# One-hot rows from small tensor-scalar operations, and staged weights read from SBUF in the first dense rounds

## The chip, the cores and the metric

The kernel runs on all 8 cores of one Trainium2 chip. The cores share nothing: each works on 2048 of the 16384 tokens (two sequences of 8192, four cores to a sequence). The metric is the device time of the slowest core in microseconds (us); less is better.

## What is computed

One layer of an encoder: a mixing stage (a gated linear recurrence beside chunked attention), cross-attention into 256 memory tokens, and a PEER layer, which is where most of the time goes and where the change lies:

```python
q = (h @ w_query).reshape(B, S, PEER_HEADS, 2, PEER_KEY_DIM)
sc = jnp.einsum('bshpk,hpnk->bshpn', q, sub_keys)        # 8 heads, 2 x 128 keys
v1, i1 = lax.top_k(sc[..., 0, :], 16)
v2, i2 = lax.top_k(sc[..., 1, :], 16)
cand = v1[..., :, None] + v2[..., None, :]               # 256 pairs per head
top_s, pos = lax.top_k(cand, 16)                         # idx = i1 * 128 + i2 of the 16 best
g = jax.nn.softmax(top_s)
act = jax.nn.gelu(jnp.einsum('td,tkd->tk', xt, expert_u[it]))
out = jnp.einsum('tk,tkd->td', g * act, expert_v[it])    # 8 x 16 of 16384 experts per token
```

The result is added to x, and a final RMSNorm follows.

## The kernel before, in words

The kernel doesn't gather experts. It computes all 16384 for every token and weights them with a matrix W[expert, token] that is zero but for the 128 chosen ones. The experts are a square of 128 by 128: i1 picks a row of it, i2 a column.

**Groups and slots.** A core's 2048 tokens are 16 tiles of 128 (NTILE), in 4 groups G of 512 tokens (NG). For each group the dense part runs 128 slots n (NS), one per expert row; 4 x 128 = 512 slots in all. In slot n (`slot`, one function per engine, in `stage_cdef`):
- TensorE makes ps_pA = ut . hf, eight matmuls of 512 columns (128 experts against 512 tokens). The weights ut come by SP in pairs of slots (`load_u`).
- ScalarE takes the gelu into ge (L1639).
- VectorE multiplies ge by the weights of this expert row into gw (L1925). The weights come from wsl, which holds 8 slots (a round R): wsl is loaded from wd_d in HBM by SP (`load_w`, L1359), and its 8 parts "a" are blocks of 64 tokens.
- TensorE, 8 slots behind, makes ps_pO = gw . vt, eight matmuls of 512 columns, and VectorE adds that to acc (L1908). vt is loaded per round (`load_v`).

**Building W.** While group G is in its dense part, the steps s = 0 to 127 of the next group run between the slots' own work (`fill`, `step`): scores (TensorE, steps 3 and later), selection of the 16 best (VectorE, `select`, 19 steps per tile from step 7), four "turns" that transpose each tile's chosen i1, i2 and gate so that they lie along the free dimension (sel3 to ps to sl, L1618 on ScalarE), and from step 85 on 32 one-hot steps k (`e_step`: 85 to 117, with a gap of one at 101). Step k serves 16 tokens. VectorE's `onehots` writes, in three operations over [128, 4, 128, 4] elements, rig = (iota == i1 column) (L1872), ohj = (iota == i2 column) (L1873) and rig = rig * gate (L1875). The last dimension holds 4 tokens, so one token's 128 values are 4 elements apart. One step later TensorE makes for each of the 16 tokens a matmul of ohj and rig, 128 by 128 with contraction over the 128 choices (L1489), four tokens to a bank of ps_pX, and ScalarE copies each bank into Wst (L1630). Wst has two buffers of 64 tokens; after every 4 steps POOL stores one to wd_d (`store_w`, L1413). Each slot of TensorE is: ps_pA, half of a one-hot step, ps_pO, the other half. VectorE's is: the sum into acc, the step's own work, the product into gw.

**Group 0.** Its steps have no dense part to stand in. They run in the cross-attention loop (i = 0 to 17, L1560 on for TensorE, L1677 on for ScalarE, L1947 on for VectorE): from i = 4 on each iteration takes 2 + 2 + 3 + 2 steps (`de.go`), on TensorE, ScalarE and VectorE alike, and `de.finish` does what is left. Then every engine waits for the last Wst and what it needs (`before_dense`), and the slots begin.

**Queues.** SP issues the loads and x stores of the cross-attention, ut, vt, gfin and wsl in one order. Ahead of slot 0: three `load_u`, the last hh_d store, `load_v(0)`, `load_v(1)`, a wait for all x stores, gfin, then `load_w(0)`, which waits until all eight stores of group 0's W are in wd_d. POOL issues casts of the expert tables to bf16 copies in HBM (`cast_rows`, L172, 128 in all: in the stages ahead, at steps s % 5 in (0, 2) of group 0, and in dense group 0 at every third slot until all are done), the W stores, after step 127 hf of group 1 (`load_h(1)`) and the first acc, and later each group's acc and y.

**Memory.** wsl, gw, acc, gfin share the region of the cross-attention's tiles (xt and others), wsl[0] and wsl[1] lying over xt. The selection's scratch (sc, sc2, rep, cand, tv and others) lies over the two Wst buffers.

## Time and profile before

| | us |
|---|---|
| median of 3 runs | 3498.92 |
| lowest, highest | 3495.3, 3747.3 |
| the profiled execution | 3496.8 |
| its span, from the first to the last instruction, on the slowest core | 3495.2 |
| spans of its 8 cores | 3478.4 to 3495.2 |

The profile is of the slowest core of one execution. Engines: PE is TensorE's matmuls, PEld its weight loads, DVE VectorE, ACT ScalarE, POOL GpSimd, SPq the DMA queue of SP. "Busy" is the time in which at least one instruction of the engine runs, "mean ns" the time of one from start to end; ends of neighbours can overlap, so equal operations in a row can start closer together than they last. PEclk is TensorE's granted clock as a share of 2.4 GHz. In a timeline a row is a run of equal instructions: start, time from the first's start to the last's end, engine, line, operation, tiles, count, and in brackets the idle time ahead of it and what ended that. In a window row, after its length, stand the busy time of each engine with the number of its instructions, PEclk, the busy share of the DMA engines and GB/s.

### The profile page before, as it was taken

The numbers are of one execution on the slowest core, as the hardware profiler recorded it, in microseconds if no ns is written. First come the engines' busy times: TensorE is split into PE (matmuls) and PEld (weight loads), VectorE is DVE, ScalarE is ACT, GpSimd is POOL, SyncE is SP. The second block draws the span as 40 slices with busy tenths as digits, with TensorE's granted clock in tenths as the row PEclk, the third lists the DMA queues.
The fourth block names the chain that finished last, engine by engine and source line by source line (L and its number), as shares of the span: only waits on it lengthen the run. The fifth ranks groups of instructions, "written<-read, shape, count | busy, mean of one in ns | idle before, by whom it ended". The sixth has DMA issues, their size and how long they took to land.

```text
span 3495.2 us, 52577 instructions; the slowest of 8 cores (3478.4 to 3495.2 us)
## 1 busy us (share of the span) xinstructions
PE 2997.4 (86%) x15304; PEld 1497.5 (43%) x15560; DVE 2245.6 (64%) x6253; ACT 1358.3 (39%) x2294; POOL 129.1 (4%) x252
## 2 busy tenths in 40 slices
PE   5775987886765464899999999999999999999999
PEld 2232433443432242344465444466444456544444
...
GB/s 122 85 115 21 81 44 110 123 144 141 94 140 120 136 157 220 193 220 213 185 223 211 236 150 175 175 193 223 228 191 155 169 193 221 224 226 201 195 187 127
DMA packets 172101, 573.63 MB, mean 164 GB/s; under 512 B 11824, under 2 KB 77744, under 8 KB 163504
## 3 DMA queue, kind: packets, MB, share of 16 engines
...
q8 instruction: 135, 2.21, 0.3%
...
## 4 chain that ended last, share of the span: by engine, by line
PE 66%; DVE 16%; issue 8%; DMA 5%; ACT 4%; DVEq 1%; SPq 0%; ACTq 0%; POOL 0%; POOLq 0%
PE ps_pO L157 23%; PE ps_pA L157 22%; PE ps_pX L1489 6%; PE ps_ppr L157 3%; PE ps_pX L157 2%; PE ps_bpX L157 2%; DMA sb_wsl<-wd_d 2%; PE ps_opr L157 2%; DVE sb_eq L1843 1%; DVE sb_eq L1840 1%; DVE sb_eq L1836 1%; PE ps_bpT L944 1%; PE ps_mpr L157 1%; PE ps_cpS L157 1%; PE ps_cpO L157 1%
## 5 line engine op out<-in xcount | busy, mean ns | idle before, releaser
L157 PE MATMUL ps_pA<-sb_hf,sb_ut 128*128 128x512 bf16 x4096 | 974.8, 381 | 12.6 <-ACT sb_ge L1639 10.1
L157 PE MATMUL ps_pO<-sb_vt,sb_gw 128*128 128x512 bf16 x3922 | 950.7, 381 | 39.1 <-DVE sb_gw L1925 15.7
L1639 ACT ACTIVATE sb_ge<-ps_pA 128x512 bf16<-128x512 f32 x512 | 305.5, 597 | 1248.4 <-PE ps_pA L157 1139.4
L157 PEld LDWEIGHTS ps_pO<-sb_vt,sb_gw 128*128 128x128 bf16 x4096 | 403.8, 99 | 495.0 <-issue 42.0
L157 PEld LDWEIGHTS ps_pA<-sb_hf,sb_ut 128*128 128x128 bf16 x4096 | 405.6, 99 | 479.9 <-issue 23.8
L1908 DVE TENSOR_TENSOR sb_acc<-ps_pO,sb_acc 128x512 f32<-128x512 f32 x512 | 354.0, 691 | 332.4 <-PE ps_pO L157 308.4
L1925 DVE TENSOR_TENSOR sb_gw<-sb_ge,sb_wsl 128x512 bf16<-128x512 bf16 x512 | 216.4, 423 | 404.6 <-ACT sb_ge L1639 313.3
L1630 ACT ACTIVATE sb_Wst<-ps_pX 128x512 bf16<-128x512 f32 x512 | 277.8, 596 | 208.9 <-PE ps_pX L1489 208.7
L1489 PE MATMUL ps_pX<-sb_rig,sb_ohj 128*128 128x128 bf16 x2048 | 283.3, 295 | 46.6 <-ACT sb_Wst L1630 24.1
L1489 PEld LDWEIGHTS ps_pX<-sb_rig,sb_ohj 128*128 128x128 bf16 x2048 | 226.3, 117 | 110.1 <-issue 61.1
L1872 DVE TENSOR_TENSOR sb_rig<-sb_iota,sb_sl 128x2048 bf16<-128x2048 bf16 x128 | 156.5, 1223 | 14.3 <-PE ps_pX L1489 14.3
L157 PE MATMUL ps_pX<-sb_wS,sb_hf 128*128 128x512 bf16 x495 | 125.9, 398 | 36.9 <-DMA sb_hf<-hh_d 35.5
L1873 DVE TENSOR_TENSOR sb_ohj<-sb_iota,sb_sl 128x2048 bf16<-128x2048 bf16 x128 | 156.1, 1220 | 0.0
L1875 DVE TENSOR_TENSOR sb_rig<-sb_rig,sb_sl 128x2048 bf16<-128x2048 bf16 x128 | 156.1, 1220 | 0.0
L992 ACT ACTIVATE sb_bP<-sb_bSn,sb_bnm 128x640 bf16<-128x640 f32 x128 | 105.6, 825 | 102.7 <-DVE sb_bnm L1028 101.8
L1028 DVE CUSTOM_DVE_ANT_0 sb_bSn<-ps_bpS,sb_abias 128x640 f32<-128x640 f32 x128 | 104.5, 820 | 32.2 <-PE ps_bpS L937 19.1
L157 PE MATMUL ps_ppr<-sb_xTp,sb_wA 128*128 128x512 bf16 x378 | 97.3, 416 | 3.4 <-DVE sb_dg L477 2.7
L157 PEld LDWEIGHTS ps_pX<-sb_wS,sb_hf 128*128 128x128 bf16 x512 | 51.9, 102 | 99.5 <-issue 46.4
L315 PE MATMUL ps_ppr<-sb_pxc,sb_gbd 128*128 128x512 bf16 x93 | 31.1, 465 | 58.0 <-ACT sb_pxc L394 57.9
L1064 DVE TENSOR_TENSOR sb_bxt<-ps_bpX,sb_bxt 128x512 f32<-128x512 f32 x32 | 22.1, 692 | 75.4 <-PE ps_bpX L157 68.6
L934 PE MATMUL ps_bpS<-sb_kT,sb_qT 64*128 64x512 bf16 x128 | 56.8, 444 | 15.4 <-DMA sb_bhm<-hmask 8.6
L1748 DVE FIND_INDEX8 sb_ti<-sb_tv,sb_sc 128x8 uint16<-128x128 f32 x256 | 68.1, 295 | 0.0
...
## 6 DMA issues: line engine op xcount, KB each, us to landing
sb_ut<-ub SPq DMA_DIRECT2D x256, 512.0 KB, 4.5
...
```

The costliest lines, as they stand in the source:

```text
L157: m = pe.matmul(out_ap, lhsT=l, rhs=r, start=(i == 0), stop=(i == n - 1))
L992: act.activation(out=Pm[g % 4][:], in_=Sn[g % 2][:], func=AF.Exp, bias=nm[t % 2][:, h:h + 1], scale=-1.0, accum_out=rs[t % 2][:, h:h + 1]) ...
L1028: dve.tensor_tensor_reduce(out=Sn[g % 2][:], in0=pS[g % 2][:, 0:640], in1=abias[:, h, :], op0=ALU.add, op1=ALU.min, scale=-1.0, scalar=1e3 ...
L1489: m = pe.matmul(p[:, t * 128:(t + 1) * 128], lhsT=ohj[k % 2][:, j, :, t], rhs=rig[k % 2][:, j, :, t], start=True, stop=True)
L1630: act.activation(out=Wst[H % 2][:, :, t0:t0 + 4], in_=bank(used["E", k, j])[:].rearrange("p (t i) -> p i t", t=4), func=AF.Copy).then_inc( ...
L1639: act.activation(out=ge[n % 2][:], in_=pA[n % 3][:], func=AF.Gelu_apprx_tanh).then_inc(S["ge"], 1)
L1748: then(dve.max_index(out=ti[:, o, 0:8], in_max=tv[:, o, 0:8], in_values=sc[:, o, :]))
L1872: dve.tensor_tensor(out=rig[i][:], in0=iv, in1=col(0), op=ALU.is_equal).then_inc(S["oh"], 1)
L1873: dve.tensor_tensor(out=ohj[i][:], in0=iv, in1=col(1), op=ALU.is_equal).then_inc(S["oh"], 1)
L1875: dve.tensor_tensor(out=rig[i][:], in0=rig[i][:], in1=col(2), op=ALU.mult).then_inc(S["oh"], 1)
L1908: dve.tensor_tensor(out=xa, in0=pO[m % 2][:], in1=xa, op=ALU.add).then_inc(S["add"], 1)
L1925: dve.tensor_tensor(out=gw[R % 2][:, i, :].rearrange("p (a t) -> p a t", a=8), in0=ge[n % 2][:].rearrange("p (a t) -> p a t", a=8), in1=ws ...
```

## The change

- `onehots` writes each token's row by itself, contiguous: rig and ohj become [128, 16, 128]. For each of the 16 tokens of a step one tensor_scalar compares iota128 with the i1 column and multiplies by the gate column (two [128, 1] f32 operands, from sl and slg), and one compares it with the i2 column. The matmuls of the step read contiguous rows and wait for one quarter of the step at a time. sl and the new slg are f32 and are filled by two copies per turn.
- Round 0 of the dense part takes its last two parts (a = 6, 7) from the two Wst buffers in SBUF, round 1 its last one (a = 7), with small products of their own; `load_first_w` loads the other 6 and 7 parts of wsl as soon as their stores have landed, and both rounds are loaded ahead of slot 0. sc and sc2 change places, so that Wst[0]'s first rows stay whole longer.
- gfin moves; its wait stands at its first use.
- On POOL, `load_h(1)` is issued at step 64 and the first acc at step 116, and no cast is issued from step 112 to the dense part.
- `de.go(i, 3)` becomes `de.go(i, 2)` on all three engines: 8 steps per iteration, 112 in the loop, 16 behind it.

```diff
@@ -90,7 +90,7 @@
     ident_d = dt_in("ident", [128, 128])
-    iota4_d = dt_in("iota4", [128, 512])
+    iota128_d = dt_in("iota128", [128, 128])
     iota16_d = dt_in("iota16", [128, 256])
@@ -1193,11 +1193,11 @@
             junk = LO.take("junk", [128, D], BF16)
-            FB = Arena(nc, base, [(72, 127)])
+            FB = Arena(nc, base, [(72, 124.5)])
+            gfin = FB.take("gfin", [128, D], F32)
             wsl = FB.take_n("wsl", [128, 8, 8, 64], BF16, 2)
...
             acc = FB.take("acc", [128, 4, D], F32)
-            gfin = FB.take("gfin", [128, D], F32)
             fst = FB.take_n("fst", [128, 4], F32, 2)
@@ -1205,14 +1205,16 @@
             Wst = HI.take_n("Wst", [128, 128, 64], BF16, 2)
-            ohj = HI.take_n("ohj", [128, 4, 128, 4], BF16, 2)
-            rig = HI.take_n("rig", [128, 4, 128, 4], BF16, 2)
-            sl = HI.take("sl", [128, 3, 512], BF16)
-            iota4 = HI.take("iota4", [128, 128, 4], BF16)
+            ohj = HI.take_n("ohj", [128, 16, 128], BF16, 2)
+            rig = HI.take_n("rig", [128, 16, 128], BF16, 2)
+            sl = HI.take("sl", [128, 2, 512], F32)
+            iota128 = HI.take("iota128", [128, 128], BF16)
             iota16 = HI.take("iota16", [128, 16, 16], BF16)
 
+            slg = Arena(nc, base, [(124.5, 127)]).take("slg", [128, 512], F32)
+
             NX = 5
-            CT = Arena(nc, base, [(72, 127)])
+            CT = Arena(nc, base, [(72, 124.5)])
             xt = CT.take_n("cxt", [128, D], F32, NX)
@@ -1229,8 +1231,8 @@
             DA = Arena(nc, base, [(w0, w0 + 16)])
+            sc2 = DA.take("sc2", [128, 16, 128], F32)
             sc = DA.take("sc", [128, 16, 128], F32)
-            sc2 = DA.take("sc2", [128, 16, 128], F32)
             DB = Arena(nc, base, [(w1, w1 + 16)])
@@ -1348,6 +1350,14 @@
                         sp.dma_start(out=ut[c % 3][:].rearrange("p a c e -> p (a c e)"), in_=ub_v[c % 64]).then_inc(S["ut%d" % (c % 3)], 16)
+
+                    def load_first_w(R, n_in, x_slots):
+                        for i in range(2):
+                            sp.wait_ge(S["wd%d" % i], 16 * ((n_in + 1 - i) // 2))
+                        for i in x_slots:
+                            sp.wait_ge(S["cxb%d" % i], 32 * len(range(i, NTILE, NX)))
+                        sp.wait_ge(S["cx_s2"], NTILE)
+                        sp.dma_start(out=wsl[R][:, 0:n_in], in_=wd_v[0, :, 0:n_in, 8 * R:8 * R + 8, :]).then_inc(S["wl%d" % R], 16)
 
@@ -1386,17 +1396,15 @@
                     load_v(1)
-                    for t in range(NX):
-                        sp.wait_ge(S["cxb%d" % t], 32 * len(range(t, NTILE, NX)))
+                    load_first_w(0, 6, (1, 2))
+                    load_first_w(1, 7, (3, 4))
+                    sp.wait_ge(S["cxb0"], 32 * len(range(0, NTILE, NX)))
                     sp.dma_start(out=gfin[:], in_=gfin_d[:, :]).then_inc(S["gfin_in"], 16)
-                    for c in range(0):
-                        load_u(c)
-                    load_w(0)
                     for n in range(N):
...
                         R = n // 8 + 1
-                        if n % 8 == (7 if R % 16 == 0 else 1) and R < N // 8:
+                        if n % 8 == (7 if R % 16 == 0 else 1) and 2 <= R < N // 8:
                             load_w(R)
@@ -1418,20 +1426,24 @@
                     pool.dma_start(out=iota16[:], in_=iota16_d.rearrange("p (a b) -> p a b", a=16)).then_inc(S["io_in"], 16)
-                    pool.dma_start(out=iota4[:], in_=iota4_d.rearrange("p (a b) -> p a b", a=128)).then_inc(S["io_in"], 16)
+                    pool.dma_start(out=iota128[:], in_=iota128_d[:, :]).then_inc(S["io_in"], 16)
                     for s in range(NS):
-                        if s % 5 in (0, 2):
+                        if s == 64:
+                            for i in range(2):
+                                pool.wait_ge(S["chs%d" % i], 32)
+                            load_h(1)
+                        if s == 116:
+                            for i in range(2):
+                                pool.wait_ge(S["chs%d" % i], 16 * 6)
+                            for t in range(NX):
+                                pool.wait_ge(S["cxb%d" % t], 32 * len(range(t, NTILE, NX)))
+                            for t in range(4):
+                                pool.dma_start(out=acc[:, t, :], in_=x2_d[t]).then_inc(S["yx%d" % t], 16)
+                        if s % 5 in (0, 2) and s < 112:
                             if 8 <= s < 84:
...
                         step(0, s)
-                    for i in range(2):
-                        pool.wait_ge(S["chs%d" % i], 16 * 6)
-                    load_h(1)
-                    for t in range(NX):
-                        pool.wait_ge(S["cxb%d" % t], 32 * len(range(t, NTILE, NX)))
-                    for t in range(4):
-                        pool.dma_start(out=acc[:, t, :], in_=x2_d[t]).then_inc(S["yx%d" % t], 16)
                     for n in range(N + 14):
@@ -1482,11 +1494,11 @@
                             k = 32 * G + e_step[s - 1]
-                            pe.wait_ge(S["oh"], 3 * k + 3)
                             for j in (0, 1) if half == 0 else (2, 3):
                                 p = ring(("E", k, j))
+                                pe.wait_ge(S["oh"], 4 * k + j + 1)
                                 for t in range(4):
-                                    m = pe.matmul(p[:, t * 128:(t + 1) * 128], lhsT=ohj[k % 2][:, j, :, t], rhs=rig[k % 2][:, j, :, t],
+                                    m = pe.matmul(p[:, t * 128:(t + 1) * 128], lhsT=ohj[k % 2][:, 4 * j + t, :], rhs=rig[k % 2][:, 4 * j + t, :],
                                                   start=True, stop=True)
@@ -1574,7 +1586,7 @@
                             turn("T2", i, lambda c, i=i: Pn[i % 2][:, c // 2, c % 2 * 128:c % 2 * 128 + 128], "cT2", "cPn", 4 * i + 4)
-                        de.go(i, 3)
+                        de.go(i, 2)
                         if i < 4:
@@ -1613,10 +1625,10 @@
                             if turn_at(s) == 0 and G >= 1:
-                                act.wait_ge(S["oh"], 96 * G)
+                                act.wait_ge(S["oh"], 128 * G)
                             c0 = turn_at(s) * 128
-                            act.activation(out=sl[:, :, c0:c0 + 128], in_=bank(used["tn", T])[:, 0:384].rearrange("p (a b) -> p a b", a=3),
-                                           func=AF.Copy).then_inc(S["slc"], 1)
+                            act.activation(out=sl[:, :, c0:c0 + 128], in_=bank(used["tn", T])[:, 0:256].rearrange("p (a b) -> p a b", a=2), func=AF.Copy)
+                            act.activation(out=slg[:, c0:c0 + 128], in_=bank(used["tn", T])[:, 256:384], func=AF.Copy).then_inc(S["slc"], 1)
                         if s - 1 in e_step:
@@ -1704,7 +1716,7 @@
                             act.activation(out=PT[i % 2][:], in_=in_small("T2", i)[:], func=AF.Copy).then_inc(S["c2e"], 1)
-                        de.go(i, 3)
+                        de.go(i, 2)
                         if i < 4:
@@ -1858,21 +1870,19 @@
                         i = K % 2
-                        iv = iota4[:].unsqueeze(1).to_broadcast([128, 4, 128, 4])
-
-                        def col(w):
-                            return sl[:, w, 16 * k:16 * k + 16].rearrange("p (q t) -> p q t", q=4).unsqueeze(2).to_broadcast([128, 4, 128, 4])
-
                         if k == 0:
...
                             dve.wait_ge(S["pw"], 4 * (K - 1))
-                        dve.tensor_tensor(out=rig[i][:], in0=iv, in1=col(0), op=ALU.is_equal).then_inc(S["oh"], 1)
-                        dve.tensor_tensor(out=ohj[i][:], in0=iv, in1=col(1), op=ALU.is_equal).then_inc(S["oh"], 1)
-                        dve.wait_ge(S["oh"], 3 * K + 1)
-                        dve.tensor_tensor(out=rig[i][:], in0=rig[i][:], in1=col(2), op=ALU.mult).then_inc(S["oh"], 1)
+                        for t in range(16):
+                            q = 16 * k + t
+                            dve.tensor_scalar(out=rig[i][:, t, :], in0=iota128[:], scalar1=sl[:, 0, q:q + 1], scalar2=slg[:, q:q + 1],
+                                              op0=ALU.is_equal, op1=ALU.mult)
+                            m = dve.tensor_scalar(out=ohj[i][:, t, :], in0=iota128[:], scalar1=sl[:, 1, q:q + 1], scalar2=None, op0=ALU.is_equal)
+                            if t % 4 == 3:
+                                m.then_inc(S["oh"], 1)
 
@@ -1909,6 +1919,8 @@
                             T = 4 * (g - 1) + t
+                            if T == 0:
+                                dve.wait_ge(S["gfin_in"], 16)
                             dve.wait_ge(S["add"], NS * g + 2 * t + 2 - 8)
@@ -1922,9 +1934,12 @@
                             dve.wait_ge(S["ge"], n + 1)
-                            dve.tensor_tensor(out=gw[R % 2][:, i, :].rearrange("p (a t) -> p a t", a=8),
-                                              in0=ge[n % 2][:].rearrange("p (a t) -> p a t", a=8), in1=wsl[R % 2][:, :, i, :], op=ALU.mult
-                                              ).then_inc(S["gw"], 1)
+                            o = gw[R % 2][:, i, :].rearrange("p (a t) -> p a t", a=8)
+                            x = ge[n % 2][:].rearrange("p (a t) -> p a t", a=8)
+                            na = 6 + R if R < 2 else 8
+                            for a in range(na, 8):
+                                dve.tensor_tensor(out=o[:, a, :], in0=x[:, a, :], in1=Wst[a - 6][:, n, :], op=ALU.mult)
+                            dve.tensor_tensor(out=o[:, 0:na, :], in0=x[:, 0:na, :], in1=wsl[R % 2][:, 0:na, i, :], op=ALU.mult).then_inc(S["gw"], 1)
 
@@ -1981,7 +1996,7 @@
                                               ).then_inc(S["c3e"], 1)
-                        de.go(i, 3)
+                        de.go(i, 2)
                         if 0 <= i - 1 < NTILE:
@@ -1992,7 +2007,6 @@
                     before_dense(dve)
-                    dve.wait_ge(S["gfin_in"], 16)
                     slots(step, slot)
@@ -2063,7 +2077,7 @@
         "ident": np.eye(128, dtype=f),
-        "iota4": g(np.broadcast_to(np.repeat(iota, 4)[None, :], (128, 512))),
+        "iota128": g(np.broadcast_to(iota[None, :], (128, 128))),
         "iota16": g(np.broadcast_to(np.repeat(iota[0:16], 16)[None, :], (128, 256))),
```

## Rows read from the trace of the kernel before

**Rows 1.** Totals of the page: busy us, share of the span, instructions

```profile
PE 2997.4 (86%) x15304; PEld 1497.5 (43%) x15560; DVE 2245.6 (64%) x6253; ACT 1358.3 (39%) x2294; POOL 129.1 (4%) x252
```

**Rows 2.** Windows in the dense part: with one-hot steps, without

```profile
1725.30:1899.70 174.40, 173.43 (x1025) 111.91 (x1040) 141.87 (x159) 85.91 (x161) 4.30 (x8) 1.00 0.60 206
...
1460.00:1600.00 140.00, 135.71 (x623) 61.58 (x635) 110.41 (x514) 38.80 (x55) 5.83 (x12) 1.00 0.80 207
```

**Rows 3.** Timeline of one dense slot with a one-hot step

```profile
1823.16 1.22 DVE L1872 TENSOR_TENSOR sb_rig<-sb_iota,sb_sl 128x2048 bf16<-128x2048 bf16 x1 [0.17 <-PE ps_pX L1489]
...
1824.62 1.10 PE L1489 MATMUL ps_pX<-sb_rig,sb_ohj 128*128 128x128 bf16 x8
...
1825.55 1.91 PE L157 MATMUL ps_pO<-sb_vt,sb_gw 128*128 128x512 bf16 x8
...
1826.58 0.42 DVE L1925 TENSOR_TENSOR sb_gw<-sb_ge,sb_wsl 128x512 bf16<-128x512 bf16 x1
...
1827.63 0.69 DVE L1908 TENSOR_TENSOR sb_acc<-ps_pO,sb_acc 128x512 f32<-128x512 f32 x1 [0.63 <-PE ps_pO L157]
...
1828.50 1.23 DVE L1872 TENSOR_TENSOR sb_rig<-sb_iota,sb_sl 128x2048 bf16<-128x2048 bf16 x1 [0.18 <-PE ps_pX L1489]
```

**Rows 4.** VectorE by line and form: line, shapes, count, busy us, mean ns

```profile
L195 DVE CAST sb_ident_b<-sb_idf 128x128 bf16<-128x128 f32 x1 | 0.2, 226 | 19.1 <-DMA sb_pflag<-pflag 19.1
...
L477 DVE TENSOR_SCALAR sb_dg<-sb_idf,sb_smalls 128x128 bf16<-128x128 f32 x16 | 3.2, 282 | 0.0
...
L475 DVE CAST sb_gbd<-sb_gbf 128x1024 bf16<-128x1024 f32 x1 | 0.7, 686 | 0.0
...
L1936 DVE TENSOR_SCALAR sb_cxs<-sb_cxt,sb_cst 128x1024 bf16<-128x1024 f32 x16 | 12.1, 755 | 4.5 <-ACT sb_cst L1660 4.5
...
L1816 DVE TENSOR_SCALAR sb_dec<-sb_dec 128x128 bf16<-128x128 bf16 x96 | 11.4, 190 | 1.8
...
L457 DVE TENSOR_SCALAR sb_pu<-sb_pti 128x1024 bf16<-128x1024 bf16 x24 | 10.1, 419 | 0.0
```

**Rows 5.** Timeline of VectorE, runs of equal operations: start, us, count

```profile
1013.96 0.71 DVE L1816 TENSOR_SCALAR sb_dec<-sb_dec 128x128 bf16<-128x128 bf16 x6
...
30.07 3.22 DVE L477 TENSOR_SCALAR sb_dg<-sb_idf,sb_smalls 128x128 bf16<-128x128 f32 x16
...
1190.80 1.28 DVE L1963 TENSOR_TENSOR sb_cxt<-ps_cpO,sb_cxt 128x512 f32<-128x512 f32 x2
...
1192.94 0.87 DVE L1975 TENSOR_SCALAR sb_cPn<-sb_cP,sb_cri 128x256 bf16<-128x256 bf16 x4 [0.17 <-DVE sb_cri L1970]
```

**Rows 6.** ScalarE by line and form, 512 elements from SBUF

```profile
L1009 ACT ACTIVATE sb_bybs<-sb_byb 128x512 bf16<-128x512 f32 x16 | 9.8, 615 | 1.7 <-DVE sb_byb L1045 1.7
...
L692 ACT ACTIVATE sb_oa<-sb_oa,sb_cst 128x512 f32<-128x512 f32 x16 | 10.2, 710 | 0.0
...
L679 ACT ACTIVATE sb_oa<-sb_otr,sb_cL 128x512 f32<-128x512 f32 x16 | 13.0, 812 | 0.0
```

**Rows 7.** Contiguous 128-column matmuls: L1522 in a timeline; min/median/max ns

```profile
1229.88 0.61 PE L1522 MATMUL ps_cpT<-sb_ident_b,sb_cxs 128*128 128x128 bf16 x8
...
L1522 PE MATMUL ps_cpT<-sb_ident_b,sb_cxs x256: 216/219/314, 903.2 to 1344.9; 128*128 128x128 bf16 x128
```

**Rows 8.** Windows: group 0's one-hot steps, and the hole behind them

```profile
1195.00:1345.00 150.00, 98.74 (x643) 66.12 (x648) 124.85 (x123) 82.13 (x163) 9.85 (x19) 0.63 0.61 168
...
1347.00:1408.00 61.00, 15.64 (x55) 6.23 (x56) 0.55 (x2) 2.40 (x4) 4.37 (x8) 0.64 0.97 238
```

**Rows 9.** Timeline at the start of the dense part

```profile
1345.58 0.56 POOL L1413 DMA_DIRECT2D wd_d<-sb_Wst  x1 [13.22 <-ACT sb_Wst L1630]
...
1352.41 1.09 ACT L1639 ACTIVATE sb_ge<-ps_pA 128x512 bf16<-128x512 f32 x2
...
1362.05 4.02 SPq L1359 DMA_DIRECT2D sb_wsl<-wd_d  x1
...
1407.45 0.76 DVE L1925 TENSOR_TENSOR sb_gw<-sb_ge,sb_wsl 128x512 bf16<-128x512 bf16 x2 [60.87 <-DMA sb_wsl<-wd_d]
```

## The prediction

> **What bounds the kernel now.** I read the page's totals first [rows 1]: TensorE is busy for 86% of the span, VectorE for 64%. Where each of them bounds, the windows tell. In the dense part (512 slots, from about 1350 us) TensorE is busy for 97 to 99% of the time at a granted clock of 1.00 [rows 2]; in the 150 us ahead of it VectorE is busy for 83% and TensorE for 66 at 0.63 [rows 8]. The profiled execution took 3496.8 us with a span of 3495.2, 2.1 us under the median of 3498.92 of the runs shown, so the sum below is made against 3497.
>
> Of the dense windows, three cover the stretches in which a slot also makes one-hot rows for the next group, one lies outside them [rows 2]. In each of the three (the first stands there, the others agree within 0.2 us) TensorE works 173.4 of 174.4 us and VectorE 141.9. Each holds 33 slots: 32 with one-hots and one without. The timeline of one such slot [rows 3] shows the loop. VectorE comes round every 1828.50 - 1823.16 = 5.34 us. In that time TensorE runs eight matmuls of ps_pA, eight of the one-hots, eight of ps_pO and eight of the one-hots, with no hole; eight one-hots take 1825.55 - 1824.62 = 0.93 us, so each dense eight takes 1.74. VectorE issues its three one-hot operations in 1826.58 - 1823.16 = 3.42 us, then the product for gw and the sum into acc, and sits idle for 0.63 + 0.18 us. Where two of these last stand back to back they start 0.76 - 0.42 = 0.34 us [rows 9] and 1.28 - 0.69 = 0.59 us (L1963, of the same form) [rows 5] apart, so VectorE needs 3.42 + 0.93 = 4.35 us of the 5.34. It has 1 us of slack a slot, 32 us in 174. That slack is the whole cover for what this change does to VectorE.
>
> **The one-hot rows, the part that decides.** Each of the 128 one-hot steps (32 per group, four groups) loses three operations of 2048 elements and gets 32 of 128: 16 that compare with a column of sl and multiply by a column of slg (two [128,1] operands), and 16 that only compare (one). Nothing in the trace has that exact form; its price is bounded so [rows 4, 5]:
> - Six 128-wide tensor_scalars with constants (L1816) stand in 0.71 us, one lasting 190 ns: they start (0.71 - 0.19) / 5 = 0.104 us apart. That is the low end. A 1024-wide one (L457) lasts 419, so an element costs 0.256 ns and 128 of them 0.033 us.
> - L477 is 128 wide with one column operand, f32 in: 16 in 3.22 us, one lasting 0.28: 0.196 apart. L1975 is 256 wide, bf16, one column: 4 in 0.87 us: 0.195 apart. Neither has the width and the type of the new ones, so the column has to be separated from the elements. A cast of the same 128 f32 without a column lasts 226 ns against 282; 1024 f32 without one 686 and with one 755. The column costs 56 and 69 ns at widths eight times apart: it is a fixed price, about 0.06. L1975 fits it too: 0.104 for 128 elements, 0.033 for 128 more, 0.06 for the column make its 0.196. One column, 128 wide bf16: 0.196 - 0.033 = 0.163 us.
> - The second column has no row on VectorE. Nothing (0.163) is the low end; the nearest rows are ScalarE's [rows 6]: 512 elements from SBUF last 615 ns with no column (L1009), 710 with one (L692), 812 with two (L679). There the second costs as much as the first. I take 0.061 on VectorE too: 0.224 us; this and 0.163 are both kept for the range.
>
> A step costs 16 x 0.224 + 16 x 0.163 = 6.19 us against 3.42. That is 81% more.
>
> The Trainium skill, "VectorE: DVE Perf Modes", the section on the TRN2 errata, prices such an instruction at 58 cycles plus elements over the mode's factor: an estimate of 94 ns, with no term for a column. It also tells to tile at 512 elements or more. The row of L1816 is near the first (0.104); the rows with a column are not. By the page's formula alone the time would be that of rival 1 below.
>
> **Dense groups 0 to 2.** VectorE then needs 32 x 6.19 + 33 x 0.93 = 228.8 us a stretch, TensorE less than before. Contiguous 128-column matmuls (L1522) stand eight in 0.61 us, one lasting 0.219: 0.056 us apart [rows 7]; the strided ones of a one-hot step take 0.93 / 8 = 0.116 [rows 3]. So TensorE's slot falls to 3.48 + 16 x 0.056 = 4.38 us. The gain is real but off the path: VectorE's 7.12 us sets the slot. Nothing else waits inside the loop: TensorE builds step k one slot behind VectorE, and the product of slot n only needs that slot's ps_pA, which stands ahead of the one-hot matmuls in TensorE's queue. Cost 228.8 - 174.4 = +54.4 us, three times: **+163 us**. With the second column free, 32 x 5.22 + 30.7 = 197.7: +70.
>
> **Group 0's one-hot steps.** They run in 1195 to 1345 us, where VectorE works 124.9 of 150 us [rows 8], 109.4 of these on one-hots; it is the bound there already. The 32 steps grow by 198.1 - 109.4 = 89 us. Idle time of 25 us, mostly waits for the cross-attention matmuls, may take up some: +64 to +89, I take **+80** (second column free: +50). Moving one step in nine of the schedule out of each tile's iteration (three to two) moves work and removes none. It leaves six one-hot steps behind the cross-attention.
>
> **The start of the dense part.** Now [rows 9]: the last store of weights goes out at 1345.58, the load of wsl is issued at 1362.05 when that has landed, and lands 45 us later; the first gw starts at 1407.45 after 60.87 us of idle VectorE, with the DMA engines at 0.97 [rows 8]. After the change the load needs stores 0 to 5 alone, and the sixth goes out 8 one-hot steps before the end, 8 x 6.19 = 50 us; the store took 16 us, and 34 are left for 0.75 MB behind the two loads of vt (4 MB), which stand ahead of it on SP. The first gw can follow as far behind the last one-hot as ps_pA, the table load and the gelu take: from 1345.58, when that store went out, to 1353.0, the end of the first gelu, in these rows; so 54 us earlier. But TensorE did 15.6 us of work in that hole [rows 8], some 12 of it beyond the first slot, and most of this comes onto the path: **-44 us**. If the load still takes 45 us behind a full DMA it is late by some 12, and -25 to -54 is the span. Of what is moved with it: gfin, acc and the second half-load sit behind the first load and are wanted 8 slots later; load_h goes out earlier on POOL; seven casts leave the crowd in front of the dense part and return, one per three slots, in dense group 0, still ahead of the loads that need them. The new waits have little behind them: on SP, behind the first load, gfin and the fourth load of ut; on POOL, behind the waits for hh_d and the x stores at step 116, the last store of weights, three steps later. The 16 + 8 small products from Wst are 64 wide and each last less than the 0.28 us of a 128-wide operation with a column [rows 4]: under 7 us in all, hidden beside TensorE's dense eights in slots without one-hots; uncovered they cost that. The second ScalarE copy per turn is as small.
>
> **Sum.** 3497 + 163 + 80 - 44 = **3696 us**.
>
> **Rivals.**
> 1. Small operations are cheap (faster). If the column's fetch hides behind the running instruction, an operation costs 0.104, VectorE's slot is 32 x 0.104 + 0.93 = 4.26, TensorE's 4.38 bounds: -0.96 x 96 = -92; group 0 -3; start -44: 3358 us. For it: L1816. Against it: L477 is sixteen such operations in a row, where a fetch had every chance to hide, and it did not. It turns at an average price p where 3 x (1024p - 143.7) + (1024p - 109.4) = 44, p = 0.143 us; my two prices average 0.194. "Advanced Engine Details and Errata" of the Trainium skill, SBUF Cachelines, asks for two hits per 16-byte line, which bf16 at a step of 8 bytes has, so strided reads would already be at full speed; the rows say 0.116 against 0.056, and the measurement decides. By the page this rival would be worth only 3450.
> 2. The second column is free: 3497 + 70 + 50 - 44 = 3573 us. For it: no row shows two on VectorE. Against: ScalarE's rows.
> 3. TensorE, now waiting 2.7 us in each 7.1, loses its clock. At 1.2 GHz its slot would be about 2 x 4.38 = 8.8 us and bound again; for half the time that is +0.8 x 96: 3775 us. For it: 0.63 granted in the loose stretch before the dense part [rows 8]. Against: the work there is mostly short matmuls, here half of each slot is dense ones.
> 4. The change doesn't do what it says: the operations run at half the rate of L1816. Then +0.033 x 4096 = +135: 3831 us. Against: L1816 and L1975 both fit the full one.
>
> **Numbers.** Forecast 50% (own range 3650 to 3745), rival 2 18%, rival 1 16%, rival 3 8%, rival 4 4%, 4% for what I don't see. From 3545 to 3785 lies the forecast, rival 2 and most of 3: 78%. About 2% is what a measurement here can tell from no change: below 3429 only rival 1 (0.14; 0.02 of it lies above, where the one-hot matmuls don't reach L1522's pace and TensorE keeps its 5.34); up to 3567 half of rival 2 and those 0.02 (0.12 with what I don't see); above, 0.74.
>
> **What would show it.** One-hot operations starting 0.22 and 0.16 us apart in turn; VectorE without idle in the three stretches, each about 229 us long; TensorE's one-hot matmuls 0.056 us apart and TensorE waiting for them; the first gw within 10 us of the last Wst and no wait for wsl there. Wrong: stretches under 174 us (rival 1), of 198 (rival 2), a granted clock under 0.9 in them (rival 3), or a wait of tens of us for wsl.

## The result: 5% slower, and the profile after

The changed kernel takes 3711.72 us in the median of 4 runs, the kernel before 3502.20 in 4 on the same chip; the ratio is **1.051, 95% interval [1.047, 1.055]**. Some executions of either kernel run with one die at a lower clock; the ratio leaves them out, the medians of runs hold them. The profiled execution of the changed kernel took 3678.5 us, 17.5 under the forecast of 3696 (which was made against a profiled execution too) and 181.7 over that of before.

Totals of the page of the changed kernel, against [rows 1]: TensorE falls from 86 to 81% of the span, VectorE rises from 64 to 70%.

```profile
PE 2982.4 (81%) x15560; PEld 1399.7 (38%) x15560; DVE 2584.5 (70%) x9989; ACT 1385.9 (38%) x2310; POOL 131.4 (4%) x252
```

Windows of the changed kernel (columns as in [rows 2]): the first of the three stretches with one-hot steps, a part without, and group 0's one-hot steps:

```profile
1752.80:1978.10 225.30, 163.36 (x1041) 82.62 (x1040) 225.30 (x1072) 92.73 (x161) 6.40 (x11) 0.95 0.51 170
...
1600.00:1740.00 140.00, 131.36 (x603) 58.93 (x602) 104.64 (x499) 36.67 (x51) 5.84 (x12) 0.99 0.82 213
...
1209.60:1419.00 209.40, 90.36 (x592) 52.47 (x592) 207.57 (x1040) 80.93 (x146) 10.11 (x19) 0.55 0.51 152
```

A stretch is 225.3 us long where it was 174.4, the other two the same. VectorE is busy for every microsecond of it; TensorE, which was busy for 173.4 of 174.4, now works 163.4 of 225.3. The engines have changed places as the bound. In group 0's one-hot steps VectorE has 2 us of idle time left in 209, where [rows 8] show 25 in 150.

VectorE's timeline of one such slot and the start of the next (operations that alternate stand one by one; 31 small ones are left out), against [rows 3]:

```profile
1804.29 0.35 DVE L1881 TENSOR_SCALAR sb_rig<-sb_iota,sb_sl,sb_slg 128x128 bf16<-128x128 bf16 x1
1804.51 0.29 DVE L1883 TENSOR_SCALAR sb_ohj<-sb_iota,sb_sl 128x128 bf16<-128x128 bf16 x1
1804.67 0.46 DVE L1942 TENSOR_TENSOR sb_gw<-sb_ge,sb_wsl 128x512 bf16<-128x512 bf16 x1
1805.01 0.73 DVE L1918 TENSOR_TENSOR sb_acc<-ps_pO,sb_acc 128x512 f32<-128x512 f32 x1
1805.61 0.35 DVE L1881 TENSOR_SCALAR sb_rig<-sb_iota,sb_sl,sb_slg 128x128 bf16<-128x128 bf16 x1
...
1811.77 0.47 DVE L1942 TENSOR_TENSOR sb_gw<-sb_ge,sb_wsl 128x512 bf16<-128x512 bf16 x1
```

Read the starts: an operation with two columns is followed 1804.51 - 1804.29 = 0.22 us later, one with a column 1804.67 - 1804.51 = 0.16 later, and the slot repeats after 1811.77 - 1804.67 = 7.10 us. No row has a bracket: VectorE waits for nothing. Its first one-hot step of this stretch starts 4 us ahead of the window's start at 1752.80:

```profile
1748.81 0.31 DVE L1881 TENSOR_SCALAR sb_rig<-sb_iota,sb_sl,sb_slg 128x128 bf16<-128x128 bf16 x1
```

By form, TensorE's one-hot matmuls, and at the end of their row what TensorE waited for ahead of them:

```profile
L1501 PE MATMUL ps_pX<-sb_rig,sb_ohj 128*128 128x128 bf16 x2048 | 212.7, 238 | 264.2 <-DVE sb_ohj L1883 258.2 <-ACT sb_Wst L1642 5.0
```

They have become faster (238 ns each, 295 before) and wait 258 us in all for the rows that VectorE writes.

The start of the dense part, timelines of POOL and SP and then of VectorE, against [rows 9]:

```profile
1420.55 0.54 POOL L1421 DMA_DIRECT2D wd_d<-sb_Wst  x1 [21.64 <-ACT sb_Wst L1642]
```

```profile
1378.57 26.05 SPq L1360 DMA_DIRECT2D sb_wsl<-wd_d  x2
```

```profile
1425.60 0.29 DVE L1941 TENSOR_TENSOR sb_gw<-sb_ge,sb_Wst 128x64 bf16<-128x64 bf16 x2 [7.03 <-ACT sb_ge L1651]
```

The first load of wsl goes out at 1378.57, 42 us ahead of the last store, and the first gw starts 5 us behind that store and waits for the gelu, not for wsl. The hole of 60.87 us is gone.

**Where the time went.** On the slowest core of either execution, marked by ScalarE's last copy to Wst in group 0 and by its gelus:

| | before | after | difference | forecast |
|---|---|---|---|---|
| last Wst copy of group 0 | 1344 | 1419 | +75 | +80 |
| from there to slot 8 | 76.7 | 25.3 | -51 | -44 |
| slots 8 to 86 of group 0 | 304.2 | 308.6 | +4 | 0 |
| three stretches with one-hots | 3 x 174.4 | 3 x 225.3 | +153 | +163 |
| last gelu | 3471.3 | 3653.0 | +182 | +199 |

The rows add up to 181, and 1 is left for the rest.

### The profile page after: what moved, and what is told of

It is laid out like the page before. It is cut to its first block, busy times and chain, and to the rows that moved or that the text cites. A ratio compares the mean times of both kernels' runs of the same rounds, so it can differ in the third digit from the quotient of the medians.

```text
span 3676.7 us, 56726 instructions; the slowest of 8 cores (3649.0 to 3676.7 us)
## 1 busy us (share of the span) xinstructions
PE 2982.4 (81%) x15560; PEld 1399.7 (38%) x15560; DVE 2584.5 (70%) x9989; ACT 1385.9 (38%) x2310; POOL 131.4 (4%) x252
## 4 chain that ended last, share of the span: by engine, by line
PE 49%; DVE 36%; issue 7%; DMA 4%; ACT 4%; DVEq 1%; SPq 0%; ACTq 0%; POOL 0%; POOLq 0%
PE ps_pO L157 17%; PE ps_pA L157 16%; DVE sb_rig L1881 11%; DVE sb_ohj L1883 9%; PE ps_ppr L157 3%; PE ps_pX L157 3%; DVE sb_acc L1918 2%; PE ps_bpX L157 2%; PE ps_opr L157 2%; DVE sb_eq L1855 1%; PE ps_cpS L157 1%; DVE sb_eq L1852 1%; DVE sb_eq L1848 1%; DVE sb_gw L1942 1%; PE ps_mpr L157 1%
## 5 line engine op out<-in xcount | busy, mean ns | idle before, releaser
L157 PE MATMUL ps_pO<-sb_vt,sb_gw 128*128 128x512 bf16 x4096 | 994.7, 387 | 68.3 <-DVE sb_gw L1942 52.9
L1881 DVE TENSOR_SCALAR sb_rig<-sb_iota,sb_sl,sb_slg 128x128 bf16<-128x128 bf16 x2048 | 736.2, 378 | 1.8 <-ACT sb_slg L1631 1.8
L1883 DVE TENSOR_SCALAR sb_ohj<-sb_iota,sb_sl 128x128 bf16<-128x128 bf16 x2048 | 647.0, 318 | 0.0
L1918 DVE TENSOR_TENSOR sb_acc<-ps_pO,sb_acc 128x512 f32<-128x512 f32 x512 | 362.2, 707 | 273.4 <-PE ps_pO L157 255.0
L1642 ACT ACTIVATE sb_Wst<-ps_pX 128x512 bf16<-128x512 f32 x512 | 298.3, 597 | 401.1 <-PE ps_pX L1501 396.2
L1942 DVE TENSOR_TENSOR sb_gw<-sb_ge,sb_wsl 128x512 bf16<-128x512 bf16 (+2 forms) x512 | 224.0, 437 | 316.3 <-ACT sb_ge L1651 284.9
L1501 PE MATMUL ps_pX<-sb_rig,sb_ohj 128*128 128x128 bf16 x2048 | 212.7, 238 | 264.2 <-DVE sb_ohj L1883 258.2
L1501 PEld LDWEIGHTS ps_pX<-sb_rig,sb_ohj 128*128 128x128 bf16 x2048 | 145.4, 105 | 375.6 <-issue 347.3
L1028 DVE CUSTOM_DVE_ANT_0 sb_bSn<-ps_bpS,sb_abias 128x640 f32<-128x640 f32 x128 | 104.5, 820 | 32.1 <-PE ps_bpS L937 17.5
L1534 PE MATMUL ps_cpT<-sb_ident_b,sb_cPn 128*128 128x128 bf16 x128 | 13.7, 272 | 81.0 <-DVE sb_cPn L1990 80.9
L157 PE MATMUL ps_cpS<-sb_Kq,sb_cxT 128*128 128x512 bf16 x256 | 72.7, 448 | 0.9 <-DVE sb_cxT L1958 0.9
## 6 DMA issues: line engine op xcount, KB each, us to landing
sb_xTp<-xTp POOLq DMA_DIRECT2D x6, 2048.0 KB, 17.5
```

What stands on the lines that cost most here:

```text
L157: m = pe.matmul(out_ap, lhsT=l, rhs=r, start=(i == 0), stop=(i == n - 1))
L1028: dve.tensor_tensor_reduce(out=Sn[g % 2][:], in0=pS[g % 2][:, 0:640], in1=abias[:, h, :], op0=ALU.add, op1=ALU.min, scale=-1.0, scalar=1e3 ...
L1501: m = pe.matmul(p[:, t * 128:(t + 1) * 128], lhsT=ohj[k % 2][:, 4 * j + t, :], rhs=rig[k % 2][:, 4 * j + t, :], start=True, stop=True)
L1642: act.activation(out=Wst[H % 2][:, :, t0:t0 + 4], in_=bank(used["E", k, j])[:].rearrange("p (t i) -> p i t", t=4), func=AF.Copy).then_inc( ...
L1881: dve.tensor_scalar(out=rig[i][:, t, :], in0=iota128[:], scalar1=sl[:, 0, q:q + 1], scalar2=slg[:, q:q + 1], op0=ALU.is_equal, op1=ALU.mult)
L1883: m = dve.tensor_scalar(out=ohj[i][:, t, :], in0=iota128[:], scalar1=sl[:, 1, q:q + 1], scalar2=None, op0=ALU.is_equal)
```

## The experiments

Eleven kernels were run. A time is that of the profiled execution where the text doesn't say median; where no ratio stands, it rests on one or two executions. In the code below, `...` marks what is left out.

**The two halves of the change.** onehot_only is the kernel before with the new one-hot rows alone; start_only is the changed kernel with the old ones.

```diff
 # start_only, in onehots()
-                        for t in range(16):
-                            q = 16 * k + t
-                            dve.tensor_scalar(out=rig[i][:, t, :], in0=iota128[:], scalar1=sl[:, 0, q:q + 1], scalar2=slg[:, q:q + 1],
-                                              op0=ALU.is_equal, op1=ALU.mult)
-                            m = dve.tensor_scalar(out=ohj[i][:, t, :], in0=iota128[:], scalar1=sl[:, 1, q:q + 1], scalar2=None, op0=ALU.is_equal)
...
+                        dve.tensor_tensor(out=rig[i][:], in0=iv, in1=col(0), op=ALU.is_equal).then_inc(S["oh"], 1)
+                        dve.tensor_tensor(out=ohj[i][:], in0=iv, in1=col(1), op=ALU.is_equal).then_inc(S["oh"], 1)
+                        dve.wait_ge(S["oh"], 3 * K + 1)
+                        dve.tensor_tensor(out=rig[i][:], in0=rig[i][:], in1=col(2), op=ALU.mult).then_inc(S["oh"], 1)
...
```

> The kernel before with the new one-hot rows alone. If VectorE's price per operation is the cause: stretches of 225 us instead of 174.4 (+51 each, +153), group 0 longer by 75, and the wait for wsl of about 60 us still there: 3497 + 153 + 75 = 3725 us, within 15. Rival: part of the loss comes from the reordered steps or the moved loads and casts; then this kernel is under 3700.

Measured: 3713.5 us, ratio 1.059 [1.051, 1.067]. The three stretches are 225.3 us, as in the whole change, and the wait for wsl is still there (slot 8 comes 76.9 us behind the last Wst copy).

> The change without its one-hot part: three operations of 2048 elements per step again, strided rows, all of the new start. If the two parts add up, the start is worth what the trace of the changed kernel shows between the last Wst of group 0 and slot 8 (76.7 us before, 25.3 after): about -51 us, 3440 to 3455, with the three one-hot stretches back at 174.4 us each. Rival: the early load of wsl was only in time because slow one-hots left it 50 us; with 8 steps of 3.42 us it has 27 us, the first gw waits for it again by 20 to 30 us, and the kernel comes to 3465 to 3480.

Measured: 3464.0 us. The stretches are back at 174.4. Slot 8 comes 32.0 us behind the last Wst copy, 45 earlier than before, but the first gw still waits for wsl:

```profile
1364.60 0.29 DVE L1943 TENSOR_TENSOR sb_gw<-sb_ge,sb_Wst 128x64 bf16<-128x64 bf16 x2 [21.33 <-DMA sb_wsl<-wd_d]
```

So each half does to the time what the forecast gave it in sign, and they add: -33 and +217 make +184, against +182 for both. The expectation for start_only was 10 us too low; the late load, which its rival had named (a wait of 20 to 30 us), and 6 us of waits in slots 8 to 86 are its miss.

**What a small operation costs.** In one_column the operation that writes rig loses its second column (the multiplication by the gate is left out); in constants no operation has a column (both compare with numbers fixed in the program, so neither the chosen indices nor the gates enter W).

```diff
 # one_column
-                            dve.tensor_scalar(out=rig[i][:, t, :], in0=iota128[:], scalar1=sl[:, 0, q:q + 1], scalar2=slg[:, q:q + 1],
-                                              op0=ALU.is_equal, op1=ALU.mult)
+                            dve.tensor_scalar(out=rig[i][:, t, :], in0=iota128[:], scalar1=sl[:, 0, q:q + 1], scalar2=None,
+                                              op0=ALU.is_equal)
 # constants
-                            dve.tensor_scalar(out=rig[i][:, t, :], in0=iota128[:], scalar1=sl[:, 0, q:q + 1], scalar2=slg[:, q:q + 1],
+                            dve.tensor_scalar(out=rig[i][:, t, :], in0=iota128[:], scalar1=float(q % 128), scalar2=0.0078125,
                                               op0=ALU.is_equal, op1=ALU.mult)
-                            m = dve.tensor_scalar(out=ohj[i][:, t, :], in0=iota128[:], scalar1=sl[:, 1, q:q + 1], scalar2=None, op0=ALU.is_equal)
+                            m = dve.tensor_scalar(out=ohj[i][:, t, :], in0=iota128[:], scalar1=float(7 * q % 128), scalar2=None, op0=ALU.is_equal)
```

> The changed kernel with the second column operand and the multiplication by the gate left out, so its weights are 0 or 1 (and more where a pair repeats) and not the gates. If the second column costs 0.060 us as the first does: the rig operations start 0.163 us apart instead of 0.223, VectorE's slot falls from 7.1 to 6.15 us, a stretch from 225 to about 195, and the time to 3678 - 3 x 30 - 31 = about 3557 us. Rival: the time belongs to something else about these rows (their writes, the alternation of two forms); then the spacing stays over 0.2 and the time over 3650.

> The changed kernel with constants in place of all columns, comparison and multiplication kept: the same number of operations and elements, but the rows no longer depend on the tokens, so W is not the reference's. If only the columns are dear: 0.10 us apart, VectorE's slot 4.2 us, TensorE bounds again at 3.48 + 16 x 0.056 = 4.4 us, stretches of 144 to 150 us, and 3678 - 3 x 78 - 90 = about 3354 us. If the second ALU stage (the multiplication) is dear, rig stays at 0.16. If the contiguous rows don't speed TensorE up, the stretches stay at 174 us and the time at about 3430.

Measured: 3566.7 us with stretches of 194.3, and 3392.8 with stretches of 142.5. Neighbours in VectorE's timelines, one_column first, then constants:

```profile
1800.02 0.26 DVE L1881 TENSOR_SCALAR sb_rig<-sb_iota,sb_sl 128x128 bf16<-128x128 bf16 x1
1800.18 0.26 DVE L1883 TENSOR_SCALAR sb_ohj<-sb_iota,sb_sl 128x128 bf16<-128x128 bf16 x1
```

```profile
1799.78 0.22 DVE L1883 TENSOR_SCALAR sb_ohj<-sb_iota 128x128 bf16<-128x128 bf16 x1
1799.88 0.22 DVE L1881 TENSOR_SCALAR sb_rig<-sb_iota 128x128 bf16<-128x128 bf16 x1
```

Start to start, the same operation takes 0.102 us with no column, 0.163 with one and 0.223 with two (2048 of each kind in the runs). A column costs 0.060 and the second as much as the first. The constants even do the multiplication, so it is the column and not the second operation that costs. The Trainium skill, "VectorE: DVE Perf Modes", the section on the TRN2 errata, gives 58 cycles plus elements over the mode's factor, an estimate of 94 ns: near the 102 of the run without columns, and far from the other two. The one_column run is also what rival 2 would have looked like: it had forecast 3573. It is 10 us over its expectation of 3557; the spacing, the stretches and group 0 (29 us less) came as expected, and the 10 stand in the slots between and behind the stretches.

The time of constants missed its expectation by 39 us. Of these, 21 lie ahead of the dense part: the last Wst copy comes at 1350 and not at 1329. ScalarE waits there 24 us in all for stores of W to land, a wait that neither before nor the changed kernel has. Another 10 lie at the start: with cheap one-hot steps the last store follows the sixth sooner, and slot 8 comes 35.7 us behind the last Wst copy, not 25. The three stretches take in sum what was expected (441 us), the first 156.4 by waits and the others 142.5; the other 8 us stand in the slots around them.

**What slows TensorE's one-hot matmuls.** pair_only is the kernel before with two tokens interleaved and not four, so that a token's values are 4 bytes apart and not 8. VectorE's three large operations stay. pair_weights does so to ohj, the stationary operand, alone.

```diff
-            ohj = HI.take_n("ohj", [128, 4, 128, 4], BF16, 2)
-            rig = HI.take_n("rig", [128, 4, 128, 4], BF16, 2)
+            ohj = HI.take_n("ohj", [128, 8, 128, 2], BF16, 2)
+            rig = HI.take_n("rig", [128, 8, 128, 2], BF16, 2)
...
-                                    m = pe.matmul(p[:, t * 128:(t + 1) * 128], lhsT=ohj[k % 2][:, j, :, t], rhs=rig[k % 2][:, j, :, t],
+                                    m = pe.matmul(p[:, t * 128:(t + 1) * 128], lhsT=ohj[k % 2][:, 2 * j + t // 2, :, t % 2], rhs=rig[k % 2][:, 2 * j + t // 2, :, t % 2],
...
```

> The kernel before with two tokens side by side in place of four: rig and ohj are [128, 8, 128, 2], three operations of 2048 elements as before, a token's values 2 elements apart. If TensorE's 0.116 us per one-hot matmul comes from the step of 4 elements and a step of 2 is read at full speed, and VectorE keeps its 1.14 us per operation: TensorE's slot 4.38 us against VectorE's 4.35, stretches of about 143 us instead of 174.4, 3497 - 3 x 31 = about 3403 us. Rival 1: a step of 2 is as slow for TensorE, nothing changes (3490 to 3500). Rival 2: VectorE falls to half its rate with an inner run of 2: 2.2 us per operation, slot 7.5 us, slower than 3690.

Measured: 3404.8 us in the median, ratio **0.971 [0.966, 0.976]**. TensorE's timeline of a slot, and below it the matmuls by form, of this kernel:

```profile
1800.68 1.89 PE L157 MATMUL ps_pA<-sb_hf,sb_ut 128*128 128x512 bf16 x8
1802.40 0.62 PE L1489 MATMUL ps_pX<-sb_rig,sb_ohj 128*128 128x128 bf16 x8
1802.86 1.89 PE L157 MATMUL ps_pO<-sb_vt,sb_gw 128*128 128x512 bf16 x8
1804.59 0.62 PE L1489 MATMUL ps_pX<-sb_rig,sb_ohj 128*128 128x128 bf16 x8
1805.05 1.89 PE L157 MATMUL ps_pA<-sb_hf,sb_ut 128*128 128x512 bf16 x8
```

```profile
L1489 PE MATMUL ps_pX<-sb_rig,sb_ohj 128*128 128x128 bf16 x2048 | 181.9, 235 | 53.8 <-ACT sb_Wst L1630 27.9 <-DVE sb_rig L1875 25.3
L1873 DVE TENSOR_TENSOR sb_ohj<-sb_iota,sb_sl 128x2048 bf16<-128x2048 bf16 x128 | 155.4, 1214 | 0.0
```

Eight one-hot matmuls take 0.46 us of TensorE's time (1802.86 - 1802.40), 0.057 each, as contiguous ones do [rows 7], and VectorE's operation keeps its 1214 ns. The slot is 4.37 us, the stretch 143.2. Nearly all of the gain of contiguous rows is had (constants, which has them, takes 142.5), and VectorE pays nothing.

> The kernel before with only ohj, the operand that is loaded as weights, in the two-token layout; rig, the moving one, keeps its step of 4. If the weight load is what the step of 4 slows down, the one-hot matmuls come to 0.056 us and the stretches to about 143 us, as with both. If the moving operand is, nothing changes (174.4 us, 0.116). If both count, something between.

Measured: 3495.8 us, stretches of 173.7. The matmuls by form, of pair_weights and of the kernel before:

```profile
L1489 PE MATMUL ps_pX<-sb_rig,sb_ohj 128*128 128x128 bf16 x2048 | 280.7, 294 | 47.0 <-ACT sb_Wst L1630 24.4 <-DVE sb_rig L1876 22.6
```

```profile
L1489 PE MATMUL ps_pX<-sb_rig,sb_ohj 128*128 128x128 bf16 x2048 | 283.3, 295 | 46.6 <-ACT sb_Wst L1630 24.1 <-DVE sb_rig L1875 22.5
```

Next to nothing moves: the step of 8 bytes in rig, the moving operand, is what TensorE pays for here. (The fourth case, rig at 4 bytes and ohj at 8, was not run.) The Trainium skill's "Advanced Engine Details and Errata", SBUF Cachelines, asks for two hits per 16-byte line; 8 bytes give two and run at 0.116 us, 4 bytes give four and run at 0.057, so by these runs two are not enough for a moving operand.

**The steps of the cross-attention loop.** after_go3 and start_go3 put back the third step in one place of each iteration, in the changed kernel and in start_only.

```diff
-                        de.go(i, 2)
+                        de.go(i, 3)
...
```

> The changed kernel with three steps again where it has two (9 per tile in the cross-attention loop instead of 8). In the runs so far VectorE idles 49 us between 905 us and the last one-hot row without the reordering and 62 us with it, both with slow one-hots. If the reordering is the cause, the last Wst of group 0 comes some 13 us earlier than in the changed kernel (about 1405 us on the slowest core) and the time is about 3665. Rival: the 13 us belong to the moved loads and casts; then the last Wst stays near 1418 and the time at 3678.

Measured: 3701.0 us, so the expected 3665 was wrong, by its second half. The last Wst copy does come earlier, at 1402 in the median of the cores against 1412. But slot 8 comes 47 to 53 us behind it, not 25. Timelines of SP and of VectorE, and below them SP's store of the last hh_d in the changed kernel and in the kernel before:

```profile
1411.14 0.32 SPq L1394 DMA_DIRECT2D hh_d<-sb_chT  x1
1411.64 0.98 SPq L1376 DMA_DIRECT2D sb_vt<-vb  x2
1413.27 10.21 SPq L1360 DMA_DIRECT2D sb_wsl<-wd_d  x2
```

```profile
1444.42 0.29 DVE L1941 TENSOR_TENSOR sb_gw<-sb_ge,sb_Wst 128x64 bf16<-128x64 bf16 x2 [33.35 <-DMA sb_wsl<-wd_d]
```

```profile
1356.96 0.32 SPq L1394 DMA_DIRECT2D hh_d<-sb_chT  x1
...
1346.65 0.32 SPq L1384 DMA_DIRECT2D hh_d<-sb_chT  x1
```

With nine steps in an iteration the last tile of the cross-attention ends with the last one-hots, its hh_d store goes out at 1411.14, and the load of wsl, behind that store on SP, at 1413.27 and not at 1378.57. In the kernel before, too, the store of the last hh_d goes out behind the last store of W (1346.65 and 1345.58 [rows 9]). The early load hangs on the steps that stand behind the cross-attention.

> The kernel with the old one-hot rows, the change's start, but three steps again in the third place of an iteration (9 per iteration, 110 or more in the loop). With the slow one-hot rows this gave group 0 back about 10 us and made the first load of wsl late by about 25. If the early load hangs on the steps that stand behind the cross-attention alone, whatever they cost, the same shows here: last Wst copy 5 to 10 us earlier than the 1346 of the run with two steps, slot 8 more than 45 us behind it, and 3475 to 3485 in all against its 3464 to 3469. Rival: with one-hot rows that take 3.4 us and not 6.2 the load is issued in time either way; then slot 8 comes 32 us behind the last Wst copy as with two steps, and the time is about 3460.

Measured: 3476.5 us. Slot 8 comes 46.6 to 51.7 us behind the last Wst copy, 31 to 42 in start_only. That copy is 4 us earlier in the median of the cores, which is within what kernels differ by that are alike up to there (1335 to 1340 in before, pair_only and pair_weights). On the slowest core the reordering is worth 12 us with the old one-hots and 22 with the new, in the median of the cores 15 and 18.

What the reordering costs shows in windows from the first cross-attention tile to the last Wst copy (changed kernel, onehot_only, before):

```profile
905.00:1418.90 513.90, 277.07 (x1667) 147.53 (x1668) 453.14 (x2139) 210.10 (x443) 30.61 (x59) 0.70 0.57 131
```

```profile
905.00:1403.70 498.70, 272.32 (x1631) 146.41 (x1651) 451.38 (x2137) 209.90 (x443) 29.29 (x57) 0.69 0.61 118
```

```profile
905.00:1343.90 438.90, 272.14 (x1637) 155.73 (x1659) 363.50 (x1210) 204.13 (x438) 28.93 (x57) 0.74 0.62 133
```

VectorE (the third busy time) is idle for 75.4 us before, 47.3 with the new one-hots in the old order, 60.8 in the new order. Its work grew by 87.9 us; 28 of that went into idle time, and on these cores the new order opened 13 of it again, all ahead of the first one-hot step, which starts at 1209.6 and not at 1189.4. These are the slowest cores, and the median is milder: VectorE's idle time from 905 us to the first one-hot step is, in the median of the cores, 43 to 48 us in the six kernels with nine steps in an iteration and 52 to 54 in the seven with eight, whatever their one-hots and loads. So the order costs about 8 us of idle time. The likely reason is that eight steps of the schedule stand in an iteration to fill VectorE's waits for the cross-attention's matmuls, and not nine.

**The start, with the pair layout.** pair_start has the pair layout and all of the change but the small operations.

> The same rows together with the new start. The two gains add: 3464 - 93 = about 3370 us (3355 to 3390). Rival: TensorE at 4.38 and VectorE at 4.35 us leave no slack, waits between them come up and the stretches stay above 155 us: 3400 and more.

Measured: 3385.7 us, 16 above the expected 3370 though inside its range, and 16 under the profiled execution of pair_only (no ratio was had). Slot 8 comes 33 to 44 us behind the last Wst copy. The DMA issues (KB each, us to landing) give the reason: 0.75 MB take 32.4 us behind 4 MB of vt and beside 2 MB of acc, which POOL issues in the same microsecond.

```profile
sb_wsl<-wd_d SPq DMA_DIRECT2D x1, 768.0 KB, 32.4
```

pair_ahead moves load_v(1) and acc behind the loads of wsl; pair_ahead2 moves load_v(1) to slot 4 and gfin to slot 12 as well.

```diff
 # SP
                     load_v(0)
-                    load_v(1)
                     load_first_w(0, 6, (1, 2))
                     load_first_w(1, 7, (3, 4))
+                    load_v(1)   # pair_ahead; pair_ahead2: in the slot loop at n == 4, gfin at n == 12
...
 # POOL: the acc loads of step 116 go behind step 127
```

> The kernel with the step-of-2 one-hot layout and all of the change's start, and with two transfers moved behind the first loads of wsl: load_v(1) on SP, and the four acc loads on POOL (2 MB, issued there at step 116, now after the last store of weights as in the kernel before). In the run without this the first load of wsl, 0.75 MB, is issued when store 5 has landed, 13 us ahead of the last Wst copy, and takes 32.4 us to land behind 6 MB of vt, acc and a store; slot 8 starts 33 to 44 us after the last Wst copy. If those transfers are what makes it late, it lands in some 18 us (the ordinary round loads of 1 MB take 17), slot 8 starts 22 to 28 us after the last Wst copy on every core, and the time is 12 to 15 us under the 3385 of the run without it: about 3371. Rival: DMA is full until then whatever the order, since the same bytes are wanted by slot 8 (acc) and slot 16 (vt of round 1); then the wait moves to acc or vt at slots 8 to 16 and the time stays at 3380 to 3390.

Measured: 3382.4 us in the median (3379.1 in the profiled execution), ratio 0.967 [0.964, 0.970]. The expected 3371 was missed, and the rival came true, in a place that it did not name. wsl lands in 15.6 us and the first gw waits for the gelu, but the load of ut for slots 6 and 7 is issued behind 2 MB of vt and gfin, and TensorE stops there (its timeline, and the DMA issues):

```profile
1377.42 3.57 PE L157 MATMUL ps_pA<-sb_hf,sb_ut 128*128 128x512 bf16 x8 [9.69 <-DMA sb_ut<-ub]
```

```profile
sb_wsl<-wd_d SPq DMA_DIRECT2D x1, 768.0 KB, 15.6
```

Slot 8 comes 36 to 39 us behind the last Wst copy, no earlier on most cores than without the move (33 to 44), and a gain over pair_start (executions of 3381.6 and 3385.7, against 3376.6, 3379.1 and 3385.6) is not shown.

> The kernel before this one (pair layout, the change's start, acc behind the last store) with load_v(1) issued at slot 4 and gfin at slot 12, behind the loads of ut for the slots ahead of them, and not ahead of slot 0. There the first load of wsl landed in 15.6 us and the first gw started 6 us after the last Wst copy, but the ut of slots 6 and 7 was issued 2 MB of vt and 0.5 MB of gfin later and landed late: TensorE waited 9.7 us for it, and slot 8 came 37 us behind the last Wst copy. If that place on SP's queue is the whole of it, slot 8 comes 27 to 30 us behind the last Wst copy, no wait of TensorE over 3 us is left in slots 0 to 8, and the time falls from 3376 to 3382 by 8 to 10 us, to 3366 to 3374. Rival: the bytes wanted by slot 16 fill the DMA engines anyway, then acc at slot 8 or vt at slot 16 takes the wait over and the time stays within 3 us of 3379.

Measured: 3376.0 us in the median (3374.7 in the profiled execution), ratio **0.963 [0.961, 0.966]**: the lowest time of this study, under both kernels of the change. Its interval overlaps with that of pair_ahead, so that it is faster than that one is not shown by the ratios. VectorE's first product, and TensorE around slot 8:

```profile
1350.83 0.29 DVE L1944 TENSOR_TENSOR sb_gw<-sb_ge,sb_Wst 128x64 bf16<-128x64 bf16 x2 [9.07 <-ACT sb_ge L1652]
```

```profile
1364.13 1.89 PE L157 MATMUL ps_pX<-sb_wS,sb_hf 128*128 128x512 bf16 x8
1365.86 3.62 PE L157 MATMUL ps_pA<-sb_hf,sb_ut 128*128 128x512 bf16 x16
1369.31 1.89 PE L157 MATMUL ps_pO<-sb_vt,sb_gw 128*128 128x512 bf16 x8
```

TensorE has no hole from slot 0 on, and slot 8 stands 25.0 to 26.5 us behind the last Wst copy on all eight cores. Of the 12 us won there only 4 reach the end (3379.1 to 3374.7), and the time is 2 over the expected range: on this core slots 8 to 86 take 317.6 us and group 0's stretch 153.5 where 304 and 143 are possible. TensorE waits 8.7 us for ut at slots 55 and 79, and in the stretch 7.5 us for ScalarE's copy to Wst, which itself waits 8.4 us for a store of W to land.

The waits for ut in slots 8 to 86 come with the new start. Added over the eight cores (waits over 0.5 us), they are 1 to 12 us, on one to three cores, in the four kernels without it, and 21 to 48 us, on five to seven cores, in the nine with it. Which part of it brings them, the casts that return in dense group 0 or the new order of the loads, was not tried.

## Why the prediction was right, and where its steps were not

- **The price of a small operation: right.** 0.224 and 0.163 us were taken, 0.223 and 0.163 measured. The step that had no row, the second column, was carried over from ScalarE's rows; that this would hold on another engine was a guess, and one_column confirms it. Rivals 1 and 2 fall with it, and rival 4 (half rate) too.
- **VectorE sets the slot: right**, 7.12 forecast, 7.10 measured, with no idle time. **Its sum: +153, not +163.** The step multiplied 7.12 by all slots of the stretch. But VectorE starts the first one-hot step 4 us ahead of the mark from which the stretch is counted (1748.81 and 1752.80), and TensorE wants the first rows only one slot later, so that the first slot still runs at TensorE's own pace (4.35 us between its gelu and the next). The lengths fit: 31 x 7.10 + 0.93 + 4.35 = 225.4 us, measured 225.3. That takes 3.5 us off each stretch.
- **TensorE's slot of 4.38 us: right** where it bounds at all, in pair_only (4.37).
- **Group 0: +75 against +80, by two errors that cancel.** VectorE's extra work was 88 us as forecast (89), but 28 of it vanished in idle time where 9 had been granted: 23 of the 25 us of [rows 8], since VectorE, itself late, found what it needed ready (1.6 us of idle time are left there in onehot_only), and 5 ahead of them. Against that, the step that moved one step in nine counted the work alone ("moves work and removes none") and priced the gap that it leaves at nothing: it opened 13 us of idle time on this core, about 8 in the median. That the sum is only 5 us off is luck.
- **The start: -51 against -44.** The first gw comes 57 us sooner behind the last Wst copy (54 forecast), and 5 us of the work that TensorE had done in the hole come onto the path, where 10 were taken. The load was in time, since slow steps of 6.2 us put 42 us between it and the last store; the forecast's hedge of a late load came true where one-hots are fast (start_only, constants, pair_start) and in the kernels with nine steps. The forecast saw only the two loads of vt ahead of the load of wsl on SP, and not the last hh_d store, which holds all three back. So it took the reordering as neutral, while the early load hangs on it: without it the same kernel is 22 us slower, 18 in the median of the cores.
- **Edits priced at nothing: not quite.** Slots 8 to 86 of group 0 take 4 us more on this core, of which 3.5 are waits for ut; the new start brings these, and which part of it is open. The small products from Wst don't show on TensorE's path: from 1420 to 1446 us it has no hole.
- **Rival 3, the clock:** the granted clock in the stretches is 0.95, where the rival had half speed for half of the time, and it costs nothing, as TensorE waits for VectorE there anyway.
- **Rival 1 as priced (3358)** was too low even on its own terms: constants has exactly its operations and takes 3393. Of the 35 us between them, 9 lie in group 0, where the last Wst copy comes 6 us later than before and not 3 earlier, 10 in the stretches (156.4 + 2 x 142.5 against 3 x 143.7), 3 at the start, whose load is late, and 13 in waits in the other slots.

The gain of contiguous rows that was called real and off the path is just that: pair_only puts it on the path and gets 2.9%.
